# Pooling layer of a hybrid decoder step: all token tiles transposed on TensorE, and the second FFN begun on the first token tile alone

## The chip, the cores and the metric

The kernel runs on all 8 cores of one Trainium2 chip. Each core gets one prompt of 2048 positions and 16 of the 128 samples (4 positions each, 64 rows); no core talks to another. The time is that of the slowest core, in microseconds (us) on the device. Three runs of the kernel before gave 4838.81, 4840.51 and 4901.89 us; the median is 4840.51 us. The profiled execution took 4838.62 us, and its slowest core, core 3, has a span of 4837.1 us.

## What is computed

Four layers of width 1024. Each is a half-step SwiGLU FFN (inner width 2816), a token mixer, and a second half-step FFN; each of the three has an RMSNorm ahead and one behind. Only the fourth layer (index 3, the pooling mixer) and the FFN behind it matter here. Cut from the reference:

```python
def swiglu(x, w_in, w_down):
    a = x @ w_in
    gate, up = jnp.split(a, 2, axis=-1)
    return (jax.nn.silu(gate) * up) @ w_down

# layer i, kind 3: mean over the last 2/4/8/16 positions by channel group, minus x, times a 256x256 matrix per group
    f = swiglu(rmsnorm(h, g[0]), ffn_w_in[i, 0], ffn_w_down[i, 0])
    h = h + FFN_HALF * rmsnorm(f, g[1])
    m, st_d = multiscale_pool(rmsnorm(h, g[2]), buf_pool, pos0, d_w_group, d_scale)
    h = h + rmsnorm(m, g[3])
    f = swiglu(rmsnorm(h, g[4]), ffn_w_in[i, 1], ffn_w_down[i, 1])
    h = h + FFN_HALF * rmsnorm(f, g[5])
```

## The kernel before

A core makes two passes over the whole trunk: pass 1 over 1024 prompt positions and the 64 sample rows, pass 2 over the other 1024 positions. The rows are held in tiles of 128 tokens, t0 to t7, and in pass 1 the 64 sample rows as t8 (folded on 128 partitions). For matmuls with tokens as the moving side they are grouped in three wide tiles: nt0 is t0 to t2, nt1 is t3 to t5 (384 columns each), nt2 is t6 and t7 (256 columns, and t8's 64 in pass 1).

A planner writes each engine's instructions in one fixed order while the program is built. It keeps a clock of its own that only matmuls move; the elementwise work of a tile is a generator (`chain_d` in the pooling layer) that yields planned delays, and `pump` puts its next piece into the engines' streams when the planned time has come. `need(nt)` ahead of a unit forces out what the tiles of nt still have to issue. On the chip, each engine runs its stream strictly in order.

In the pooling layer `ffn_down` (called through `tok_mm`) makes the output of the first FFN tile by tile; t6 and t7 come last and are interleaved. Behind each tile `chain_d` runs: norm and residual (`post`), norm, a split in two bf16 parts, pooling as 32 small matmuls (16 for t8), an eviction by ScalarE, the 256x256 matrices as 8 matmuls, `post` again, and then `pre`: sum of squares on ScalarE (`sumsq`), an add on VectorE and a power on GpSimd (`rstd`), and in `to_xn` the normalised bf16 tile `xmb` on VectorE. This must be turned so that channels lie on partitions (`xn`). `to_xn` has two ways for it. With `dly` None it issues one DMA transpose on SyncE's queue (line 651). With a number it waits so long by the planner's clock, then makes 8 transposes of 128x128 on TensorE into one PSUM bank, and a ScalarE copy moves them to `xn`. `t.dly` is None for every tile but t7. In the pooling layer t6 and t7 take the TensorE way with 4.0, and t8 has a form of its own; t0 to t5 go through the DMA.

The FFN's first half is `ffn_in`. Its unit (q, jj, nt) is 8 matmuls for the gate and 8 for the up part of 128 inner channels of one wide tile, then Silu on ScalarE and a multiply on VectorE. Two jj share the two weight slots of pair q. Of the 11 pairs the first `lead` are walked in a special order, since the later tiles are not ready yet; their slots are given back only when nt2 has had them too. `lead` is 2 everywhere but in the FFN behind the pooling layer, where it is 3.

Weights come through a ring of 16 slots, f32 in HBM, cast to bf16 by DMAs that GpSimd issues (`w_issue`, in plan order; each waits for the matmul issued before it). In the interleaved part of `ffn_down` they are issued as soon as a slot is free.

Of the kernel before, what the change touches and what calls it, by code (L numbers as in the profile page):

```python
# [369 lines left out]
def build_program():  # L370
# [40 lines left out]
    with contextlib.ExitStack() as st:  # L411
# [164 lines left out]
        def w_get(key, shape, dt=BF16):  # L576
            k = PIDX[key]
            while WS.nxt <= k:
                w_issue()
            return A.at(slot_off(k), shape, dt), ('ws', WS.slot[k])  # L580
# [161 lines left out]
        def pre(t, gp, gpid, dly='t', gap=3.0):  # L742
            if t.fold:
                yield from pre_fold(t, gp, gpid, 2.5, 2.6)
                return
            a = sumsq(t.P, h[0:t.P, t.idx, :], [('h', t.idx)])
            yield gap
            yield from to_xn(t, a, gp, gpid, t.dly if dly == 't' else dly)
# [34 lines left out]
        def need(nt):  # L783
            for t in nt.taus:
                S.need(t.idx)
# [4 lines left out]
        def ffn_in(g_, l, s, nts, lead, gains_fn):  # L790
            MODE.chain = 'all'

            def unit(q, jj, nt):
                j = 2 * q + jj
                n = nt.n
                need(nt)
                gv, gid = w_get((g_, 'fi', l, s, q, 0), [8, 256])
                uv, uid = w_get((g_, 'fi', l, s, q, 1), [8, 256])
                ps, pids = pair('all')
                pe([I.matmul(ps[:, 0:n], lhsT=gv[:, kc, jj * 128:(jj + 1) * 128], rhs=xn[:, kc, nt.sl],  # L800
                             start=(kc == 0), stop=(kc == 7)) for kc in range(8)], 8 * MM(n), xn_ids(nt) + [gid], [pids[0]])
                pe([I.matmul(ps[:, 512:512 + n], lhsT=uv[:, kc, jj * 128:(jj + 1) * 128], rhs=xn[:, kc, nt.sl],
                             start=(kc == 0), stop=(kc == 7)) for kc in range(8)], 8 * MM(n), xn_ids(nt) + [uid], [pids[1]])
                k = nxt('sg', 3)
                p.op('act', I.activation(out=sg[k][:, 0:n], in_=ps[:, 0:n], func=AF.Silu), reads=[pids[0]], writes=[('sg', k)])
                p.op('dve', I.tensor_tensor(out=gb[:, j, nt.sl], in0=ps[:, 512:512 + n], in1=sg[k][:, 0:n], op=ALU.mult),
                     reads=[pids[1], ('sg', k)], writes=[('g', nt.idx, j)])
                S.pump()

            for ahead in (nts[:2], nts[2:]) if lead > 2 else [[nt] for nt in nts]:  # L810
                for q in range(lead):
                    for jj in range(2):
                        for nt in ahead:
                            unit(q, jj, nt)
            for q in range(lead):
                w_free((g_, 'fi', l, s, q, 0), (g_, 'fi', l, s, q, 1))
            gains_fn()
            for q in range(lead, NQ):
                for jj in range(2):
                    for nt in nts:  # L820
                        unit(q, jj, nt)
                w_free((g_, 'fi', l, s, q, 0), (g_, 'fi', l, s, q, 1))
# [683 lines left out]
        def chain_d(g_, t, ps, pids):  # L1506
# [109 lines left out]
            gf, gfid = w_get((g_, 'gpf', 0), [D], F32)  # L1616
            yield from post(t, mp, mpids, gm, gmid, False)
            yield 1.2
            yield from pre(t, gf, gfid, 4.0 if t.idx in (6, 7) else 't')

# [107 lines left out]
        for g_ in range(NG):  # L1730
            taus = [Tok(i, 128, i // 3 if i < 6 else 2) for i in range(8)]
            if g_ == 0:
                taus.append(Tok(8, 64, 2))
            taus[7].dly = 7.0
            nts = [NTile(0, 0, 384, 0, taus[0:3]), NTile(1, 384, 384, 0, taus[3:6]),
                   NTile(2, 768, 256, NS if g_ == 0 else 0, taus[6:])]
            if g_ == 0:
                load_x(0, taus[0])
                load_gain(gpre, 'gpre', 0)
                WS.limit = 2  # L1740
                w_pump(True)
                for t in taus[1:]:
                    load_x(0, t)
                gens = [chain_first(g_, t) for t in taus[0:3]]
                while gens:
                    gens = [g for g in gens if next(g, 'end') != 'end']
                WS.limit = 4
                w_pump(True)

                def more():  # L1750
                    for k in range(1, 3):
                        for i, t in enumerate(taus[3 * k:3 * k + 3]):
                            S.spawn(t.idx, chain_first(g_, t), 2.5 * i)
                        yield 7.6
                        WS.limit = 4 + 4 * k
                        w_pump(True)
                    WS.limit = len(plan)
                    w_pump()
                S.spawn('more', more())
                S.pump()  # L1760
                S.spawn('setup', setup_gen(), 45.0)
            for l in range(4):
                r0 = l * 6

                def gains_f0(r0=r0, l=l, g_=g_):
                    row_gains(r0 + 1, r0 + 2)

                def gains_f1(r0=r0, l=l, g_=g_):
                    row_gains(r0 + 5, r0 + 6 if l < 3 else (0 if g_ + 1 < NG else None))

                if g_ == 0 and l == 1:
                    S.spawn('dsmp', d_sample_gen(), 45.0)
                    S.spawn('dwgt', d_weight_gen(), 80.0)
                ffn_in(g_, l, 0, nts, 2, gains_f0)
                if g_ == 0 and l == 1:
                    S.need('dsmp')
                    S.need('dwgt')
                if l == 0:
                    S.need('setup')
                if l < 3:  # L1780
                    ffn_down(g_, l, 0, taus, spawn_f)
                    (mixer_a, mixer_b, mixer_c)[l](g_, nts, taus)
                    ffn_in(g_, l, 1, nts, 2, gains_f1)
                else:
                    d_prep(g_)
                    ffn_down(g_, l, 0, taus, lambda t, ps, pids: S.spawn(t.idx, chain_d(g_, t, ps, pids)), 6)

                    def gains_d():
                        lent_close((g_, 'lo', 0), [('lo', 0), ('lo', 1)])
                        lent_close((g_, 'hi', 0), [('hi', 0), ('hi', 1)])  # L1790
                        w_free((g_, 'dwb', 0), (g_, 'gpm', 0), (g_, 'gpf', 0))
                        gains_f1()
                    ffn_in(g_, l, 1, nts, 3, gains_d)
                if l < 3:
                    ffn_down(g_, l, 1, taus, spawn_f)
                else:
                    ffn_down(g_, l, 1, taus, lambda t, ps, pids: S.spawn(t.idx, chain_last(g_, t, ps, pids)))
# [90 lines left out]
```

How the kernel before makes its waits and increments, by code:

```python
    def _emit_waits(self, eng, deps):  # L69
        for sk in sorted(deps, key=str):
            v = deps[sk]
            if sk == ('e', eng) and eng in ('pe', 'sp'):
                continue
            if self.waited[eng].get(sk, 0) >= v:
                continue
            self.waited[eng][sk] = v
            sem = self.semh[sk]
            self.streams[eng].append(lambda e, sem=sem, v=v: e.wait_ge(sem, v))
# [26 lines left out]
    def op(self, eng, fns, reads=(), writes=()):  # L105
        writes = list(writes) + [b for b in reads if isinstance(b, tuple) and b[0] == 'ps']
        deps = self._deps(reads, writes)
        self._emit_waits(eng, deps)
        if callable(fns):
            fns = [fns]
        self.ecount[eng] += 1
        c = self.ecount[eng]
        sem = self.semh[('e', eng)]
        for f in fns[:-1]:
            self.streams[eng].append(f)
        last = fns[-1]
        self.streams[eng].append(lambda e, last=last, sem=sem: last(e).then_inc(sem, 1))
        tok = (('e', eng), c)
        self._record(tok, reads, writes)
        return tok
# [1 line left out]
    def dma(self, q, pairs, key, reads=(), writes=(), transpose=False):  # L122
# [8 lines left out]
            self.dcount[sk] += 16  # L131
            if transpose:
                self.streams[q].append(lambda e, out=out, in_=in_, sem=sem: e.dma_start_transpose(out=out, in_=in_).then_inc(sem, 16))
            else:
                self.streams[q].append(lambda e, out=out, in_=in_, sem=sem: e.dma_start(out=out, in_=in_).then_inc(sem, 16))
        tok = (sk, self.dcount[sk])
```

## Time and profile before

| | us |
|---|---|
| median of three runs | 4840.51 |
| profiled execution | 4838.62 |
| its span, core 3 | 4837.1 |
| TensorE matmul busy in the span | 4558.8 (94%) |
| TensorE idle | 268.8 |
| VectorE busy | 1709.9 (35%) |
| ScalarE busy | 1194.1 (25%) |
| GpSimd busy | 628.7 (13%) |

The page's slices show TensorE at nine tenths or more nearly throughout; 105.5 us of its 268.8 us of idle time end with a VectorE result. The chain that ended last is 85% TensorE and 5% DMA. In the views below `ps` is PSUM and `big` the one SBUF array in which all tiles live, so that a row's operands tell little but their shapes: `ps<-big 128x384` are units of the FFN's first half (128x256 or 128x320 for nt2), `128x512` its second half, `128x128` bf16 transposes and pooling, `128x16` pooling. Line 179 and line 135 are helpers that record every instruction.

### The profile page before, as it was taken

What the parts mean: (1) busy time and instruction counts of PE and PEld (TensorE: products, weight loads), DVE (VectorE), ACT (ScalarE), POOL (GpSimd) and SP (SyncE); (2) the same over time, 40 slices, a digit from 0 to 9 for tenths busy, and PEclk for the clock granted to TensorE, in tenths of its full rate; (3) what the DMA queues carried; (4) which work ended last, traced back from release to release, by engine and by line L of the source; (5) the groups of instructions that cost most, each with busy time, mean ns of one, the idle gap of its engine ahead of it and who ended that gap; (6) DMA issues with size and microseconds to landing.
All of it is one profiled execution on the core that took longest, in us unless ns stands there. A gap on an engine that the chain in (4) does not pass through costs nothing.

```text
span 4837.1 us, 81576 instructions; the slowest of 8 cores (4817.3 to 4837.1 us)
## 1 busy us (share of the span) xinstructions
PE 4558.8 (94%) x30098; PEld 2704.3 (56%) x30098; DVE 1709.9 (35%) x2946; ACT 1194.1 (25%) x2330; POOL 628.7 (13%) x1098
## 2 busy tenths in 40 slices
PE   7987999999999899996999978999999998999799
PEld 4544656555555455553646555665565654656364
DVE  2235333364232542334232334232633235232522
ACT  2123222222121421223212213121222224121321
POOL 2101111111010210112111101010110112010210
PEclk9998999999999999998999989999999999999899
DMA  8467728265363543525547275553663737536451
GB/s 166 82 100 132 129 49 146 51 111 98 54 111 58 109 88 59 101 51 77 100 103 129 53 134 88 100 100 71 104 113 54 122 56 120 88 59 113 67 95 42
DMA packets 309138, 445.43 MB, mean 92 GB/s; under 512 B 172351, under 2 KB 217599, under 8 KB 308734
## 3 DMA queue, kind: packets, MB, share of 16 engines
q0 software_dynamic: 87696, 319.79, 39.3%
q1 hardware_dynamic: 221054, 120.43, 11.8%
q8 instruction: 248, 4.06, 0.4%
q14 instruction: 140, 1.15, 0.1%
HBM read 705.68 MB, written 18.60 MB: 150 GB/s over the span
## 4 chain that ended last, share of the span: by engine, by line
PE 85%; DMA 5%; DVE 4%; issue 3%; ACT 2%; SPq 1%; POOL 0%; DVEq 0%; ACTq 0%; POOLq 0%
PE ps L179 85%; DVE big L179 4%; ACT big L179 2%; DMA big<-xg 1%; DMA big<-big 1%; DMA xg<-big 1%; DMA big<-xp 1%; SPq L135 0%; DMA big<-wst 0%; POOL big L179 0%; DMA o_sp_n<-big 0%; DVEq L78 0%; SPq L133 0%; ACTq L78 0%; POOL big L135 0%
## 5 line engine op out<-in xcount | busy, mean ns | idle before, releaser
L179 PE MATMUL ps<-big 128*128 128x384 bf16 (+9 forms) x30098 | 4558.8, 323 | 268.8 <-DVE big L179 105.5
L179 PEld LDWEIGHTS ps<-big 128*128 128x128 bf16 (+2 forms) x30098 | 2704.3, 99 | 2122.9 <-issue 359.4
L179 DVE TENSOR_TENSOR big<-ps,big 128x384 bf16<-128x384 f32 (+6 forms) x1423 | 880.5, 620 | 2010.8 <-PE ps L179 1975.5
L179 ACT ACTIVATE big<-ps 128x384 f32<-128x384 f32 (+5 forms) x1480 | 825.3, 561 | 2759.7 <-PE ps L179 2730.7
L135 POOL DMA_DIRECT2D big<-wst x608 | 327.8, 554 | 2422.6 <-PE ps L179 2410.7
L179 DVE SCALAR_TENSOR_TENSOR big<-big 128x1024 f32<-128x1024 f32 (+7 forms) x567 | 581.8, 1031 | 159.0 <-POOL big L179 95.3
L179 ACT ACTIVATE big<-big 128x1024 bf16<-128x1024 f32 (+6 forms) x403 | 335.8, 848 | 857.5 <-DVE big L179 777.0
L179 POOL TENSOR_TENSOR big<-big 128x1 f32<-128x1 f32 (+1 forms) x434 | 288.2, 665 | 1713.1 <-DVE big L179 1712.3
L179 DVE TENSOR_SCALAR big<-big 128x1 f32<-128x1 f32 (+2 forms) x432 | 77.8, 182 | 769.2 <-ACT big L179 748.6
L179 DVE TENSOR_TENSOR big<-big 128x384 bf16<-128x384 f32 (+12 forms) x116 | 77.5, 671 | 57.1 <-ACT big L179 26.8
L179 DVE SCALAR_TENSOR_TENSOR big<-big,ps 128x384 bf16<-128x384 f32 (+1 forms) x64 | 27.7, 433 | 63.6 <-PE ps L179 50.5
L179 ACT ACTIVATION_READ_ACCUMULATOR big<-ps 128x1 f32 x221 | 43.0, 195 | 0.0
L179 DVE TENSOR_TENSOR big<-big,ps 128x1024 f32<-128x1024 f32 (+1 forms) x36 | 40.7, 1130 | 5.3 <-PE ps L179 3.2
L179 ACT ACTIVATION_READ_ACCUMULATOR big<-big 128x1 f32 (+1 forms) x221 | 41.2, 187 | 0.0
L179 DVE SCALAR_TENSOR_TENSOR big<-ps,big 128x384 f32<-128x384 f32 (+2 forms) x64 | 32.3, 505 | 18.2 <-PE ps L179 16.4
L179 POOL TENSOR_SCALAR_AFFINE_SELECT big<-big 128x64 bf16<-128x64 bf16 (+7 forms) x50 | 12.6, 257 | 62.6 <-DVE big L179 57.6
L179 DVE COPY big<-big 128x2 f32<-128x2 f32 (+2 forms) x99 | 16.5, 166 | 8.1 <-PE ps L179 2.7
L179 DVE CAST big<-big 128x1024 bf16<-128x1024 f32 (+3 forms) x21 | 13.4, 637 | 3.5 <-POOL big L179 1.9
L179 DVE TENSOR_SCALAR big<-ps 128x1 f32<-128x1 f32 x24 | 3.7, 156 | 23.0 <-PE ps L179 22.6
L179 ACT ACT_TABLE_LOAD x5 | 6.4, 1283 | 17.7 <-PE ps L179 12.2
L179 DVE MEMSET big<- 128x1 f32 (+5 forms) x90 | 4.7, 75 | 3.5 <-PE ps L179 2.7
L179 DVE COPY big<-ps 128x4 f32<-128x4 f32 (+2 forms) x10 | 1.6, 161 | 0.7 <-PE ps L179 0.7
(6 smaller groups left out, 1.1 us busy)
## 6 DMA issues: line engine op xcount, KB each, us to landing
big<-wst POOLq DMA_DIRECT2D x608, 512.0 KB, 8.2
big<-gains SPq DMA_DIRECT2D x52, 512.0 KB, 5.9
big<-xg SPq DMA_DIRECT2D x48, 284.0 KB, 6.7
big<-xp SPq DMA_DIRECT2D x16, 512.0 KB, 5.3
yp<-big SPq DMA_DIRECT2D x16, 512.0 KB, 2.9
big<-xg SPq DMA_DIRECT2D x16, 283.0 KB, 9.9
xg<-big SPq DMA_DIRECT2D x32, 96.0 KB, 3.8
big<-xgs SPq DMA_DIRECT2D x12, 256.0 KB, 6.3
```

The costliest lines, as they stand in the source:

```text
L135: self.streams[q].append(lambda e, out=out, in_=in_, sem=sem: e.dma_start(out=out, in_=in_).then_inc(sem, 16))
L179: return lambda e: getattr(e, name)(*args, **kwargs)
```

## The change

Three edits, all of them in or behind the pooling layer, and so made twice in the program, once a pass.

1. `chain_d` calls `pre` with 4.0 for every tile: t0 to t5 are turned on TensorE and copied by ScalarE, as t6 and t7 were; no DMA transpose is left in the pooling layer.
2. In `ffn_in` with `lead` over 2 the first two pairs are done on nt0 alone (4 units), then on nt1 (4 units); the further pairs of the lead then alternate between nt0 and nt1, a pair at a time; nt2 comes last, as before.
3. `lead` behind the pooling layer is 4 instead of 3.

```diff
-            for ahead in (nts[:2], nts[2:]) if lead > 2 else [[nt] for nt in nts]:
-                for q in range(lead):
-                    for jj in range(2):
-                        for nt in ahead:
-                            unit(q, jj, nt)
+            if lead > 2:
+                order = [(q, nt) for nt in nts[:2] for q in range(2)]
+                order += [(q, nt) for q in range(2, lead) for nt in nts[:2]]
+                order += [(q, nt) for q in range(lead) for nt in nts[2:]]
+            else:
+                order = [(q, nt) for nt in nts for q in range(lead)]
+            for q, nt in order:
+                for jj in range(2):
+                    unit(q, jj, nt)
...
-            yield from pre(t, gf, gfid, 4.0 if t.idx in (6, 7) else 't')
+            yield from pre(t, gf, gfid, 4.0)
...
-                    ffn_in(g_, l, 1, nts, 3, gains_d)
+                    ffn_in(g_, l, 1, nts, 4, gains_d)
```

The instructions in order, engine by engine, show what this does. First SyncE's queue over the pooling layer of pass 1 (`-` is before, `+` would be the change):

```order
 L135 DMA big<-gains 128x1024 x2
-L133 DMA_TRANSPOSE big<-big 128x8x128 x4
 L135 DMA o_sp_n<-big 64x512 x2
-L133 DMA_TRANSPOSE big<-big 128x8x128 x2
 L135 DMA dhalo<-big 128x1024 x2
 L135 DMA big<-gains 128x1024 x2
```

The six transposes are gone from the queue, ahead of and behind the store of the samples' pooling state (`o_sp_n`); what else is in it keeps its order.

Next TensorE in pass 2, from the last token matmuls of `ffn_down` (`128x512`) and t5's 8 group matmuls (`128x256`) into the first units of the FFN. Before:

```order
L179 MATMUL ps<-big 128x512 x16
L179 MATMUL ps<-big 128x256 x8
L179 MATMUL ps<-big 128x512 x4
L179 MATMUL ps<-big 128x384 x64
L179 MATMUL ps<-big 128x128 x2
```

And of the change:

```order
L179 MATMUL ps<-big 128x512 x16
L179 MATMUL ps<-big 128x256 x8
L179 MATMUL ps<-big 128x128 x8
L179 MATMUL ps<-big 128x512 x8
L179 MATMUL ps<-big 128x384 x64
L179 MATMUL ps<-big 128x128 x10
```

The 8 transposes of t4 stand behind t5's group matmuls. The 64 matmuls of the next row are 4 units in both: (q0, nt0), (q0, nt1), (q0, nt0), (q0, nt1) before, with the second unit the first to want t5; all four on nt0 in the change (q0 and q1), and only then t5's 8 transposes, with the first two of t6's pooling matmuls in one row.

Last VectorE at the same place. `ps,big 128x384` is the multiply of a unit, `SCALAR_TENSOR_TENSOR` a residual, a scaling or a normalised tile, `TENSOR_SCALAR` the add of `rstd`. Before:

```order
L179 TENSOR_TENSOR big<-big 128x1024
L179 TENSOR_TENSOR big<-ps,big 128x384
L179 TENSOR_SCALAR big<-big 128x1
L179 TENSOR_TENSOR big<-ps,big 128x1024
L179 SCALAR_TENSOR_TENSOR big<-big 128x1024
L179 TENSOR_SCALAR big<-big 128x1
L179 SCALAR_TENSOR_TENSOR big<-big 128x1024
L179 TENSOR_TENSOR big<-ps,big 128x384
```

And of the change:

```order
L179 TENSOR_TENSOR big<-ps,big 128x384
L179 TENSOR_SCALAR big<-big 128x1
L179 TENSOR_TENSOR big<-ps,big 128x1024
L179 SCALAR_TENSOR_TENSOR big<-big 128x1024 x2
L179 TENSOR_TENSOR big<-big 128x1024
L179 TENSOR_SCALAR big<-big 128x1
L179 TENSOR_TENSOR big<-ps,big 128x384
L179 SCALAR_TENSOR_TENSOR big<-big 128x1024
L179 TENSOR_SCALAR big<-big 128x1
L179 SCALAR_TENSOR_TENSOR big<-big 128x1024
```

The last `SCALAR_TENSOR_TENSOR` of each makes t5's `xmb`. Before, it stands after one multiply, right behind its own add; in the change two pieces of t6's work, a second multiply, t7's residual and t7's add have come between the first multiply and it.

## Rows read from the trace of the kernel before

**Rows 1.** View of all cores: span and mean granted TensorE clock; three of eight.
```profile
core 3: 4837.1 us, clock 0.976
core 4: 4835.3 us, clock 0.977
...
core 7: 4829.3 us, clock 0.976
```
**Rows 2.** Timeline of TensorE, pass 2: start, duration, form, count [idle before <- what ended it].
```profile
4537.78 30.68 PE L179 MATMUL ps<-big 128*128 128x256 bf16 x196 [3.79 <-ACT big L179]
4593.36 15.10 PE L179 MATMUL ps<-big 128*128 128x384 bf16 x104 [24.90 <-DMA big<-big]
```
**Rows 3.** Timeline of TensorE, pass 1, the same columns.
```profile
2197.86 13.26 PE L179 MATMUL ps<-big 128*128 128x256 bf16 x104 [3.56 <-ACT big L179]
...
2220.30 16.95 PE L179 MATMUL ps<-big 128*128 128x1 f32 x126 [2.81 <-ACT big L179]
2240.91 1.08 PE L179 MATMUL ps<-big 128*64 128x256 bf16 x8 [3.66 <-DVE big L179]
2269.94 16.35 PE L179 MATMUL ps<-big 128*128 128x384 bf16 x140 [27.95 <-DMA big<-big]
...
2298.53 1.74 PE L179 MATMUL ps<-big 128*128 128x128 bf16 x15 [2.16 <-DVE big L179]
```
**Rows 4.** The chain that ended last, pass 1: start, duration, what held it.
```profile
2225.69 10.30 DMA o_sp_n<-big
...
2244.95 24.74 DMA big<-big
```
**Rows 5.** The same chain in pass 2.
```profile
4579.80 13.32 DMA big<-big
```
**Rows 6.** DMA issues, 2170 to 2216 us: op xcount, median us to landing.
```profile
big<-big SPq DMA_TRANSPOSE x4, 3.1
```
**Rows 7.** DMA issues, 2224 to 2250 us: the same, with KB each.
```profile
big<-wst POOLq DMA_DIRECT2D x8, 512.0 KB, 22.4
...
big<-big SPq DMA_TRANSPOSE x2, 25.6
```
**Rows 8.** Waits of core 7, 2200 to 2320 us: in total, times, longest.
```profile
PE ps L179 <- DMA big<-big: 17.5, 1, 17.5
```
**Rows 9.** Waits of core 4, the same stretch.
```profile
PE ps L179 <- DMA big<-big: 32.1, 1, 32.1
```
**Rows 10.** Stretches of core 3: length, busy us (instructions) PE, PEld, DVE, ACT, POOL, clock, DMA, GB/s.
```profile
4613.45:4618.65 5.20, 5.20 (x35) 3.13 (x33) 2.69 (x6) 3.02 (x6) 0.97 (x2) 1.00 0.01 3
4538.00:4545.00 7.00, 7.00 (x25) 3.15 (x24) 5.10 (x8) 3.17 (x5) 1.51 (x3) 0.60 0.23 42
4593.00:4599.00 6.00, 5.64 (x21) 2.82 (x22) 0.39 (x1) 0.49 (x1) 0.00 (x0) 0.56 0.00 0
2298.50:2298.97 0.47, 0.44 (x8) 0.47 (x9) 0.47 (x1) 0.00 (x0) 0.00 (x0) 1.00 0.00 0
```
**Rows 11.** ScalarE by form, 4500 to 4620 us: xcount | busy us, mean ns | idle before.
```profile
L179 ACT ACTIVATE big<-ps 128x1024 bf16<-128x1024 f32 x21 | 21.2, 1016 | 7.7 <-PE ps L179 6.6 <-ACT big L179 0.6
```
**Rows 12.** TensorE by form, 4621.2 to 4621.66 us, the same columns: a batch of 8 transposes.
```profile
L179 PE MATMUL ps<-big 128*128 128x128 bf16 x8 | 0.6, 219 | 0.0
```
**Rows 13.** Timeline of all engines, pass 2, the way to t5's `xmb`.
```profile
4574.47 1.27 DVE L179 SCALAR_TENSOR_TENSOR big<-big 128x1024 f32<-128x1024 f32 x1
4575.83 1.06 ACT L179 ACTIVATE big<-big 128x1024 bf16<-128x1024 f32 x1 [3.03 <-DVE big L179]
...
4578.39 1.28 DVE L179 SCALAR_TENSOR_TENSOR big<-big 128x1024 bf16<-128x1024 f32 x1 [1.15 <-POOL big L179]
```
**Rows 14.** Timeline of VectorE, pass 2, 4511 to 4517 us: `xmb` of t0.
```profile
4513.81 1.28 DVE L179 SCALAR_TENSOR_TENSOR big<-big 128x1024 bf16<-128x1024 f32 x1
```
**Rows 15.** The same view, 4536 to 4539 us: `xmb` of t2.
```profile
4536.72 1.29 DVE L179 SCALAR_TENSOR_TENSOR big<-big 128x1024 bf16<-128x1024 f32 x1
```
**Rows 16.** Timeline of TensorE: the matmuls around t4's first four of `ffn_down`.
```profile
4512.02 1.46 PE L179 MATMUL ps<-big 128*128 128x512 bf16 x6
```
**Rows 17.** The same view: the last token matmul and the FFN's first unit, pass 2.
```profile
4565.49 2.82 PE L179 MATMUL ps<-big 128*128 128x512 bf16 x16
```

## The prediction, made before the changed kernel was run

> **What bounds the kernel now.** I read the spans of the cores first, since the slowest sets the time: 4837.1 us for core 3, and cores 4 and 7 within 8 us of it [rows 1]. TensorE is busy 94% of the span, so only what makes it wait or adds to it counts. So I went through TensorE's timeline around the two places that the change touches.
>
> In pass 2 it waits twice [rows 2]: 3.79 us for ScalarE, and 24.90 us for a DMA `big<-big`, which can only be a transpose. By the order, the wait stands at the first unit on nt1, after one unit on nt0. In pass 1 there are five waits of over 2 us [rows 3]: 3.56, 2.81, 3.66, 27.95 (the DMA again) and 2.16, together 40.14. Of both passes 68.8 us, 52.9 of them for the transpose of t5.
>
> Why the transpose is late is seen in two places. In the chain it takes 24.74 us in pass 1 [rows 4] and 13.32 us in pass 2 [rows 5]. Early in the pooling layer, with little else in the DMA engines, four of them landed in 3.1 us each (median); the two issued after 2224 us took 25.6 us, beside eight weight loads of 22.4 us each [rows 6, 7]. They wait among the weight loads that the interleaved end of `ffn_down` issues at once. The chain also shows the store of `o_sp_n`, 10.30 us, ahead of t6's and t5's work: t6's `post` needs the buffer that it reads.
>
> The other cores wait likewise, but not equally: 17.5 us in pass 1 on core 7 and 32.1 us on core 4 [rows 8, 9].
>
> **Edit 1, removed.** Twelve DMA transposes, six a pass, and with them both waits for the DMA.
>
> **Edit 1, added on TensorE.** 12 times 8 transposes. Those that t6 had take 0.44 us of TensorE for 8 and the next unit follows them [rows 10]; I take 0.45 us a tile, 5.4 us in all. Singly each shows 219 ns [rows 12], but they overlap; were they paid one by one, 96 would cost 21.0 us.
>
> The Trainium skill ("TensorE: Matmul & The Clock Gate", Part 4: PE-mode transpose) gives about 275 ns for one 128x128 bf16 transpose in a kernel's context. By it the edit would add 26.4 us where I count 5.4. No batch here bears that out: the row has 8 in 0.44 us.
>
> **Edit 1, added elsewhere.** Each tile also needs a ScalarE copy. The eviction of the same 1024 columns takes 1.02 us [rows 11]: 6.1 us a pass, on an engine that is busy 25% of the span; I take it as hidden, except where it stands ahead of an item of the chain (about 1 us on t8's way in pass 1).
>
> **Edit 1, new waits.** TensorE is in order, so at each batch it stands until VectorE has made `xmb`, and everything behind it stands too: the matmuls of `ffn_down` and the pooling of the next tile. In pass 2, t0's transposes come after t4's first token matmuls, of which six matmuls around took 4512.02 to 4513.48, so that the four end at about 4513.1, while `xmb` ends at 4513.81 + 1.28 = 4515.09 [rows 14, 16]: 2.0 us of waiting. t2's `xmb` ends at 4538.01 [rows 15], where TensorE before was itself waiting until 4537.78; now it comes there with two groups of matmuls fewer done (1.7 us), so this wait becomes about 3.1 us in place of 3.79, and TensorE is some 2.6 us later than before from there on. With t3's and t4's batches it begins the FFN 3.5 us later than its 4565.7 [rows 17], at 4569.2.
>
> **Edit 2, pass 2 walked through.** A unit of 384 columns takes 2.6 us (two in 5.20 [rows 10]). Before, (q0.0, nt0) is followed by the long wait. Now four units on nt0 run from 4569.2 to 4579.6. Is t5 ready? Before, the last steps to its `xmb` were the residual at 4574.47 and the tile itself, 4578.39 to 4579.67 [rows 13]. The start of this chain moves with TensorE by 3 us at most, but the order on VectorE has got longer ahead of it: more of t6's work, one more multiply, t7's residual and t7's add, which needs a sum of squares on ScalarE in between. Item by item, with the durations of [rows 11, 13] and each in its engine's order: t5's group matmuls and t4's batch end at 4568.5. ScalarE copies t4 (to 4569.7) and sums squares for t5 and t6 (4571.7); Silu (4572.2); t7's sum (4573.2). VectorE has t5's product at 4572.1, a multiply, t7's product at 4574.7, t5's residual at 4576.0, t6's scaling at 4577.3. ScalarE makes t6's high part (4578.4) and t5's next sum (4579.4), VectorE t6's low part (4579.7), an add, a multiply (4580.6) and t7's residual (4581.9). ScalarE sums for t7 (4583.0), VectorE adds (4583.4), and t5's `xmb` runs 4583.5 to 4584.8. TensorE, done at 4579.6, waits 5.2 us. Then the transposes (0.45), t6's pooling (1.35, as 32 matmuls of it took before), in which ScalarE's copy hides, and (q0.0, nt1) at 4586.8. Before it began at 4593.36, with three units on nt0 (7.8) and t6's pooling (1.35) still to come, and ran 6 us at a clock of 0.56 [rows 10], which cost 2.6 us. So 6.6 + 7.8 + 1.4 + 2.6 = 18.4 us, less what is left of low clock after the new wait.
>
> **Pass 1.** The same, but t5's `xmb` waits for the store of `o_sp_n`, which I expect to land 1.5 us later than before, since it stands behind weight loads and not behind a transpose. t8's group matmuls now stand ahead of (q0.0, nt0), so TensorE waits some 5.9 us for them where it waited 3.66 after a unit. After that it waits 0.4 us for t5, and three times for t8's and t6's norms (4.5, 2.5 and 1.3 us), because the units' multiplies on VectorE stand between t8's steps. With 2.0, 3.1 and 2 us in the earlier part this makes 22 of 40.1.
>
> **Edit 3.** The lead keeps two more slots: 8 of FFN weights and 5 of the mixer, leaving 3 of 16 for q4 and half of q5. The burst after the lead has q4's 14 us ahead of it, and a load among others takes 22.4 us for eight in flight [rows 7], its first one far less. I count nothing. Its gain, 4 more units ahead of nt2, is nothing too: before, no wait of over 0.2 us stood at nt2.
>
> **Clock.** After the long waits the granted clock was 0.56 for 6 us, but after a wait of only 3.79 us it was 0.60 for 7 us [rows 2, 10], which is the lower of the two levels (1.2 GHz) for most of it, and cost 2.8 us. So the new waits of 5 us will cost nearly the same as those that they replace: I count 1 us of gain.
>
> **Sum, core 3.** Removed 40.1 + 28.7; left or new 22 + (2.0 + 3.1 + 5.2 = 10.3); transposes 5.4; clock 1. So 68.8 − 32.3 − 5.4 + 1 = 32.1 us. The stall of pass 1 differs by core, and in the change nothing of that difference is left, since no transpose waits for the DMA: core 7 gains 10.5 less (21.6: 4829.3 − 21.6 = 4807.7), core 4 gains 4.1 more (36.2: 4799), core 3 ends at 4805. No other core is expected above these. So the slowest is near 4807.5, 29.6 less than 4837.1. The profiled execution is 1.9 us below the median of the runs; I put the difference on the median: 4840.5 − 30 = 4810.5, say 4810 us, 0.6% less. The measurement of this kernel can tell about 2% from no change, so this is within it.
>
> **Unknown terms and their bounds.** The new wait at t5 in pass 2: from 0 (its `xmb` as before, 4579.67) to about 8 (everything ahead of it shifted by another residual and sum of squares). The waits for t8's norms: from 0 to twice what I count. Waits at the twelve batches: 0 to 3.8 each, by the longest wait for ScalarE or VectorE now [rows 2]. Low clock: 0 to 2.8 us for each of five waits. The best ends give a gain of about 45 us, the worse ones together about 10.
>
> **Rivals.**
> *The wait moves to the norms* (0.13). VectorE, ScalarE and GpSimd in turn bound the chains of t5 to t8; if each pass waits 8 us more than I count, about six more items of VectorE (1.27 each), the gain of 30 is 14: 4826. For it: the waits on VectorE in pass 1 already. Against: in pass 2 there were none but one.
> *More is gained* (0.08). The DMA engines lose six transposes in the busiest stretch, the store lands 5 us sooner (half its 10.30), t8's waits behind it shrink by 5 more, and t5's in pass 2 goes from 5.2 to nothing with its low clock (7): gain 30 + 17 = 47, 4793.
> *The transposes were not the point* (0.03). The next thing wanted at nt1 is as late: nothing gained, 5.4 us added: 4846. Against: in pass 2 t5's `xmb` was ready at 4579.67 and TensorE stood until 4593.36.
>
> The Trainium skill ("Advanced Engine Details and Errata", X-Bar Transpose (TRN2)) says that transpose DMAs are as fast as regular ones. The trace agrees in both states, 3.1 us alone and 25.6 beside loads of 22.4; it is the company that makes them late.
>
> *The other side: slower* (0.04). Every batch makes the in-order TensorE wait for `xmb`, since the planner's 4.0 us are less than the way takes. The change wins 30 with the waits that I count; it decides at 2.5 us more for each of the twelve batches, and at 3.8 more, the longest wait for ScalarE now [rows 2], the time is 4810 + 46 = 4856. Against: only t0 and t2 of pass 2 come before their `xmb` in my walk.
> *The higher price of a transpose* (0.02). If the 96 don't overlap and cost 21.0 us in place of 5.4, the time is 4810 + 15.6 = 4826.
>
> **How the numbers follow.** The forecast, a gain of 18 to 42 us (4798 to 4822), has 0.70. The range reaches from 4796 to 4830: it takes in the forecast, the rival of the norms and the higher price, 0.85, and leaves out most of the larger gain, and the two without a gain. Over 2% would be 97 us, more than all waits of the two places together, and a loss of that size needs 8 us at each batch: faster 0.01, within 2% 0.98, slower 0.01.
>
> **What would show it.** No DMA transpose in the two stretches, and no wait for a DMA at the first unit on nt1. In pass 2 a wait of 2 us before the first batch, of 3 before the third, and of 5 after four units on nt0, ended by VectorE. In pass 1 a wait of about 6 us for t8's group matmuls, ended by VectorE. 96 more matmuls, 12 more ScalarE copies. From the first pooling matmul to t6's transposes some 18 us less in each pass on core 3, and nearly the same length on all cores. Wrong would be: a wait for weights after the lead, batches that wait over 3 us each, or a stretch in pass 1 that still differs by core.

## The result, and the profile after

The two executions of the changed kernel that can be compared took 4818.48 and 4824.86 us; the ratio to the kernel before is 0.9958, 95% interval 0.9938 to 0.9977, so about 20 us less (11 to 30). (The median of all four executions is 5048.68 us, since two of them, like one of the kernel before, ran with one die at a much lower clock.) The prediction was 4810 us, a gain of 30: right in direction, in its range, 10 us too good. Four more comparable executions of the same kernel, beside six of the kernel before, gave 0.9925 (0.9904 to 0.9946), 36 us less. The two intervals overlap, so part of the difference between 20 and 36 can be chance; the rest needs explaining in both directions.

| | before | after |
|---|---|---|
| profiled execution, slowest core | 4837.1 us | 4816.9 us |
| mean of the spans of the eight cores | 4830.1 us | 4798.7 us |
| shortest to longest span | 4817.3 to 4837.1 | 4779.2 to 4816.9 |
| the two stretches, pass 1 / pass 2 | 566.8 / 510.4 us | 549.7 / 493.7 us |
| DMA packets | 309138 | 296468 |

The stretches are from layer 3's first FFN unit to the next pass or the end, mean over the cores; they contain all that the change touches. They lose 17.1 and 16.8 us, 33.9 together; core by core it is 28 us (cores 1 and 7, where the stall of pass 1 was shortest) to 41 us. Counted another way, TensorE's idle time in the two stretches fell by 41.4 us, its busy time, taken as if at full clock, grew by 6.4, and low clock cost 1.1 more (means over the cores). The mean over the cores of the whole span loses 31.4 us. The slowest core loses only 20.2, and it is another core:

The view of all cores, after:
```profile
core 2: 4779.2 us, clock 0.985
...
core 4: 4787.7 us, clock 0.981
...
core 6: 4816.9 us, clock 0.980
core 7: 4812.1 us, clock 0.981
```

TensorE's timeline of the changed kernel, core 6, pass 2 (it answers to [rows 2]):
```profile
4514.17 20.06 PE L179 MATMUL ps<-big 128*128 128x128 bf16 x160 [1.97 <-DVE big L179]
4535.09 12.27 PE L179 MATMUL ps<-big 128*128 128x128 bf16 x92 [0.86 <-DVE big L179]
4548.84 26.58 PE L179 MATMUL ps<-big 128*128 128x128 bf16 x184 [1.48 <-DVE big L179]
4579.66 22.62 PE L179 MATMUL ps<-big 128*128 128x128 bf16 x192 [4.24 <-DVE big L179]
4604.14 21.12 PE L179 MATMUL ps<-big 128*128 128x128 bf16 x149 [1.86 <-DVE big L179]
```
The 24.90 us for a DMA are gone. Each line starts with 128x128 matmuls, the batches of t0, t2, t3, t5 and t7, and each waits for VectorE's `xmb`: 10.4 us in all. That this is the forecast sum (10.3) is luck: the three waits that were forecast came to 7.1, and t3's and t7's batches, 3.3 together, were not in the list.

The same in pass 1 (it answers to [rows 3]):
```profile
2178.95 20.06 PE L179 MATMUL ps<-big 128*128 128x128 bf16 x160 [1.87 <-DVE big L179]
...
2222.95 18.34 PE L179 MATMUL ps<-big 128*128 128x1 f32 x122 [3.22 <-ACT big L179]
2242.23 3.34 PE L179 MATMUL ps<-big 128*64 128x256 bf16 x24 [0.94 <-DVE big L179]
2246.23 0.78 PE L179 MATMUL ps<-big 128*128 128x128 bf16 x10 [0.66 <-DVE big L179]
...
2257.97 9.30 PE L179 MATMUL ps<-big 128*128 128x1 f32 x66 [4.44 <-ACT big L179]
2269.84 12.73 PE L179 MATMUL ps<-big 128*128 128x128 bf16 x100 [2.57 <-DVE big L179]
2284.65 15.52 PE L179 MATMUL ps<-big 128*128 128x128 bf16 x105 [2.09 <-DVE big L179]
```
Here 18.0 us of waits are left (22 forecast), 12.3 of them for t8's sums of squares (the `128x1` lines) and for the last two batches. t5's own batch waits 0.66 us. The group matmuls of t8 waited 0.94 us, not 5.9: the second part of the store of `o_sp_n` landed 6.0 us after its issue, not 10.3 [rows 4]. This is no matter of the core: it took 5.9 to 14.2 us on the eight cores before, and 3.9 to 7.8 now. DMA issues of core 6, 2224 to 2250 us (it answers to [rows 7]; there is no transpose):
```profile
big<-wst POOLq DMA_DIRECT2D x10, 512.0 KB, 10.8
o_sp_n<-big SPq DMA_DIRECT2D x2, 128.0 KB, 5.1
```

From the first pooling matmul to t6's transposes all cores now take nearly the same: 122.8 to 126.4 us in pass 1 (132 to 147 before), 104 to 106 in pass 2 (123 to 126 before). On core 3 it is 17 and 19 us less, where some 18 were forecast for each.

Why is core 6 slow? Waits of TensorE for `xg`, the gathers of the convolution mixer of layer 0, 2500 to 3000 us (total, times, longest), first core 2, then core 6:
```profile
PE ps L179 <- DMA big<-xg: 21.2, 4, 17.4
```
```profile
PE ps L179 <- DMA big<-xg: 37.6, 3, 26.1
```
The shortest span goes with the smallest of these waits, and the two longest spans with the two largest (core 7: 34.7). This is a place that the change doesn't touch. Over both passes core 6 waited 62.3 us for gathers and core 2 42.5: that is 20 of the 38 us between their spans. The rest goes with a lower clock (0.980 against 0.985) and was not traced further. The kernel before had the same trait, in pass 1 more than in pass 2 (15.1 to 33.1 us by core, against 26.0 to 32.3): its slowest core, core 3, waited 64.2 us for gathers in all, its fastest, core 5, 41.7.

### The profile page after: what moved, and what is told of

Same layout as the page of the kernel before. It is cut to its first block, busy times and chain, and to the rows that moved or that the text cites. A ratio compares the mean times of both kernels' runs of the same rounds, so it can differ in the third digit from the quotient of the medians.

```text
span 4816.9 us, 81713 instructions; the slowest of 8 cores (4779.2 to 4816.9 us)
## 1 busy us (share of the span) xinstructions
PE 4573.1 (95%) x30194; PEld 2711.4 (56%) x30194; DVE 1710.1 (36%) x2946; ACT 1204.6 (25%) x2342; POOL 625.8 (13%) x1098
## 2 busy tenths in 40 slices
DMA packets 296468, 442.31 MB, mean 92 GB/s; under 512 B 159679, under 2 KB 204927, under 8 KB 296062
## 4 chain that ended last, share of the span: by engine, by line
PE 86%; DVE 4%; DMA 4%; issue 3%; ACT 2%; SPq 0%; POOL 0%; DVEq 0%; ACTq 0%; POOLq 0%
PE ps L179 86%; DVE big L179 4%; ACT big L179 2%; DMA big<-xg 1%; DMA big<-xp 1%; DMA xg<-big 1%; DMA big<-wst 1%; SPq L135 0%; POOL big L179 0%; DVEq L78 0%; DMA big<-big 0%; SPq L133 0%; ACTq L78 0%; POOL big L135 0%; POOLq L78 0%
## 5 line engine op out<-in xcount | busy, mean ns | idle before, releaser
L179 PE MATMUL ps<-big 128*128 128x384 bf16 (+8 forms) x30194 | 4573.1, 323 | 234.4 <-DVE big L179 126.2
L179 PEld LDWEIGHTS ps<-big 128*128 128x128 bf16 (+3 forms) x30194 | 2711.4, 100 | 2095.7 <-issue 338.1
L179 ACT ACTIVATE big<-ps 128x384 f32<-128x384 f32 (+6 forms) x1492 | 835.9, 564 | 2753.7 <-PE ps L179 2717.2
L179 DVE SCALAR_TENSOR_TENSOR big<-big 128x1024 f32<-128x1024 f32 (+8 forms) x567 | 581.9, 1031 | 162.7 <-POOL big L179 97.6
L179 DVE SCALAR_TENSOR_TENSOR big<-ps,big 128x384 f32<-128x384 f32 (+2 forms) x64 | 32.3, 505 | 18.2 <-PE ps L179 16.4
L179 POOL TENSOR_SCALAR_AFFINE_SELECT big<-big 128x64 bf16<-128x64 bf16 (+7 forms) x50 | 12.6, 257 | 62.6 <-DVE big L179 57.7
L179 ACT ACT_TABLE_LOAD x5 | 6.4, 1283 | 16.8 <-PE ps L179 12.2
```

The lines of the kernel that those rows point to most:

```text
L179: return lambda e: getattr(e, name)(*args, **kwargs)
```

## The experiments

Theory: the stall was t5's DMA transpose among the weight loads; edits 1 and 2 remove it; the gain is 31 to 35 us on the mean over the cores; what the slowest core shows of it is set by transfers elsewhere. Rivals: the order of the units carries the gain; the change slows one core; the transpose is slow by itself.

In all comparisons the figure is the **mean over the eight cores' spans**, averaged over the comparable executions, against the kernel before on the same chip: 4820.5 us (6 executions) for the first four runs, 4826.0 (11) for e5b_loads_held, n0_all_tensor, n7_lags and n8_halo_early, 4827.2 (15) for the other four. Each of these three groups ran on a chip of its own, so a comparison across groups, as that of the last four runs with n0_all_tensor, goes by the kernel before on both chips. From execution to execution the mean varies by 2 to 7 us (standard deviation), the slowest core by 2 to 18; only for the kernel before, on two of the three chips, was the slowest core the steadier of the two.

| run | mean over cores, against before | slowest core, ratio (95%) |
|---|---|---|
| e1_transposes | −28.9 | 0.9942 (0.9928 to 0.9957) |
| e2_order | −17.4 | 0.9962 (0.9946 to 0.9978) |
| e3_lead3 | −32.9 | 0.9935 (0.9920 to 0.9951) |
| again | −34.7 | 0.9925 (0.9904 to 0.9946) |
| e5b_loads_held | −20.3 | 0.9960 (0.9936 to 0.9984) |
| n0_all_tensor | +31.4 | 1.0068 (1.0048 to 1.0087) |
| n7_lags | +17.3 | 1.0036 (1.0020 to 1.0051) |
| n8_halo_early | +37.6 (one execution) | none |
| n6_five_batches | +47.5 | 1.0088 (1.0059 to 1.0118) |
| n9_loads_held | +25.9 (two executions) | none |
| n8b_halo_setup_end | +28.8 | 1.0064 (1.0033 to 1.0095) |
| n10_all | +11.6 | 1.0025 (0.9996 to 1.0055) |

### The changed kernel again

> The changed kernel once more, unchanged, beside the others on the same chip. Theory A (the gain is at the two mixers and alike on all cores, and the slowest core is picked by transfers of the convolution mixer that differ from core to core): mean over the cores 28 to 34 us under the kernel before's, slowest core 15 to 30 under, and which core is slowest changes from run to run or is one that waits longest for the convolution mixer's gathers (xg), with the stretches of the pooling mixer alike on all cores (122.8 to 126.4 us in pass 1, 104.4 to 109 in pass 2). Rival B (the change itself slows one core, core 6): core 6 is slowest again in every run, by more than 10 us over the mean, and is not so in the kernel before.

Mean over the cores −34.7, slowest core 36 us less, both a little beyond what theory A says. The slowest core was 4, 5, 5 and 6 in four executions, and core 6 was it in two of the six of the kernel before, so the rival of a slow core 6 falls. The gain of the mean was 31.4 and 34.7 us in the two places, and what the slowest showed, 20 and 36, went by how far one core stuck out over the mean: 18 us in the first profiled execution (28 in the second), 12 on average here, against 7 and 13 for the kernel before. That the gathers set it is shown by the traces in part only: the waits for them and the spans rise together over the cores (correlation 0.89 in the first profiled execution and 0.78 here, 0.55 to 0.83 in the other profiled executions on this chip, 0.66 for the kernel before), but no run here takes these waits away from the changed kernel.

### The edits apart

Edit 1 alone:
```diff
-            yield from pre(t, gf, gfid, 4.0 if t.idx in (6, 7) else 't')
+            yield from pre(t, gf, gfid, 4.0)
```


> Edit 1 alone: every tile of the pooling mixer is transposed on TensorE (lag 4.0), the next FFN keeps its old order (feature pairs in step on both token tiles, lead of three). Theory A (each edit takes away the wait it touches): no DMA transpose is left in the two mixers. The wait for t5 is moved ahead of t3's and t4's queue no more, so pass 2 loses 24.9 us on TensorE and gets back up to 13 (x5 is still 14.5 us behind the last ffn_down unit while both token tiles are wanted at once), pass 1 loses 24 to 28 and gets back the same; mean over the cores of the spans 18 to 25 us under that of the kernel before, slowest core 10 to 25 under. Rival B (the order of the units carries the gain): within 5 us of the kernel before. Rival C (edit 1 carries all of it): 31 us under on the mean, as the changed kernel.

Edits 2 and 3 alone (the order of `ffn_in` as in the change, `ffn_in(g_, l, 1, nts, 4, gains_d)`, `pre` as before):

> Edits 2 and 3 alone: two feature pairs on the first token tile before the second one is touched, lead of four, but t0 to t5 keep their DMA transposes. Theory A: two pairs on the first tile put 4 units, 10.4 us at full clock, where only 2 half-rows stood, so about 7.8 us of each pass's long wait (24 to 28 us) is filled: mean over the cores 12 to 18 us under the kernel before; a wait of 15 to 20 us stands in front of the first unit on the second token tile, ended by a DMA transpose. Rival B (the order carries the gain): 25 us or more under. Rival C: within 4 us of the kernel before.

Edits 1 and 2, with this one line back:
```diff
-                    ffn_in(g_, l, 1, nts, 4, gains_d)
+                    ffn_in(g_, l, 1, nts, 3, gains_d)
```


> Edits 1 and 2 with the lead left at three. Theory A (edit 3 is worth nothing): mean over the cores within 4 us of the changed kernel's (4798.7 in its profiled execution). Rival B (the lead of four gives t6 to t8 the time they need): in pass 1 the waits in front of the third token tile grow by up to 5 to 10 us and the mean over the cores lies 5 to 10 us above the changed kernel's, in pass 2 nothing changes.

Edit 3 is worth nothing that can be told: −32.9 against −34.7. The other two overlap: −28.9 and −17.4 alone, −34.7 together. Edit 1 alone gave more than the 18 to 25 that I expected. By stretch, mean over the cores of the profiled executions:

| | pass 1 | pass 2 |
|---|---|---|
| before | 566.8 | 510.4 |
| edit 1 | 547.9 (−18.9) | 499.2 (−11.2) |
| edits 2, 3 | 557.4 (−9.4) | 499.4 (−11.0) |
| all, again | 548.5 (−18.3) | 493.3 (−17.1) |

In pass 1 edit 1 does everything, and edit 2 on top of it nothing. Waits over 2 us around the pooling layer with edit 1 alone, core 0, first pass 1, then pass 2:
```profile
2219.65 17.21 PE L179 MATMUL ps<-big 128*128 128x1 f32 x122 [3.22 <-ACT big L179]
2248.27 6.86 PE L179 MATMUL ps<-big 128*128 128x384 bf16 x32 [5.48 <-ACT big L179]
2264.72 12.74 PE L179 MATMUL ps<-big 128*128 128x128 bf16 x100 [2.57 <-DVE big L179]
2279.55 10.64 PE L179 MATMUL ps<-big 128*128 128x128 bf16 x75 [2.09 <-DVE big L179]
```
```profile
4554.00 1.01 PE L179 MATMUL ps<-big 128*128 128x128 bf16 x8 [9.46 <-DVE big L179]
```
Pass 1 has nearly the list of the changed kernel. The 5.48 us stand at the first unit on nt1 and are for the ScalarE copy of t5's batch, which comes behind other work. ScalarE, same core, 2245.5 to 2248.4 us (the copy is the last line):
```profile
2245.62 1.39 ACT L179 ACTIVATE big<-ps 128x384 f32<-128x384 f32 x2
2246.90 0.20 ACT L179 ACTIVATION_READ_ACCUMULATOR big<-ps 128x1 f32 x1
2246.99 1.02 ACT L179 ACTIVATE big<-ps 128x1024 bf16<-128x1024 bf16 x1
```
Edit 2 does take this wait away (0.61 is left in the changed kernel), but TensorE then comes too early to t8's next sum of squares and waits 4.44 us there, where it waits 0.15 with edit 1 alone. So in pass 1 the order only moves the wait on to t8's chain. In pass 2, without t8, t5's `xmb` is late by 9.46 us and its copy by 1.3 more, and here three more units on nt0 pay: 4.24 are left. With the order alone the wait for the DMA is still there, shorter (slightly under the 15 to 20 us expected), core 0:
```profile
2269.04 16.37 PE L179 MATMUL ps<-big 128*128 128x384 bf16 x116 [14.57 <-DMA big<-big]
...
4576.83 43.43 PE L179 MATMUL ps<-big 128*128 128x384 bf16 x309 [12.88 <-DMA big<-big]
```

### Is it the company of the loads?

The kernel before, its DMA transposes and its order kept; only weight loads are held:
```diff
                 WS.slow = S.now
+                WS.cap = PIDX[(g_, 'fi', 3, 1, 2, 0)]
...
+                if WS.cap is not None and t.idx == 5:
+                    WS.cap = None
+                    WS.due = S.now + 3.0
+                    WS.slow = max(WS.slow, WS.due)
```
(`w_pump` issues nothing from `WS.cap` on; the second piece stands behind the DMA transpose in `to_xn`.)

> The kernel before with nothing of the change; only the weight loads of the next FFN are held: the four for feature pairs 0 and 1 go out at the end of ffn_down as they did, those from pair 2 on wait until t5's DMA transpose has been issued. Theory A (t4's and t5's DMA transposes are late because eight weight loads are in the DMA engines ahead of and beside them): the two transposes land in 3 to 12 us instead of 25, the waits of 24 to 28 us shrink to 8 to 15, and the mean over the cores is 15 to 32 us under the kernel before's. Rival B (a DMA transpose is slow when another runs beside it, or the wait is the norm's and not the transfer's): the two still land 20 us or more after their issue, and the kernel stays within 5 us of before. Rival C (held loads come too late): a new wait for a weight of pair 2 stands in the first units, and the gain is given back.

Mean over the cores −20.3 (−22.9 without the profiled execution, whose cores 4 to 7 took 17 to 42 us longer than its cores 0 to 3; core 0 is read below): company it is, and without it 20 to 23 of the changed kernel's 35 us are had with not one instruction more on TensorE. DMA issues in pass 2, 4552 to 4565 us, core 0:
```profile
big<-big SPq DMA_TRANSPOSE x1, 3.1
```
Alone in the engines t5's transpose takes 3.1 us, as the early ones did [rows 6]. But TensorE still waits. Timeline, same place:
```profile
4558.28 1.28 DVE L179 SCALAR_TENSOR_TENSOR big<-big 128x1024 bf16<-128x1024 f32 x1 [1.17 <-POOL big L179]
4559.69 1.23 SPq L133 DMA_TRANSPOSE big<-big  x1
...
4563.00 3.36 PE L179 MATMUL ps<-big 128*128 128x384 bf16 x10 [15.08 <-DMA big<-big]
```
The wait of 15.08 us began at 4547.92; `xmb` was written at 4559.56. So 11.6 us are the norm's way and 3.4 the transfer. The view names the DMA, since it came last. The stall had two parts: the transfer, which edit 1 takes away, and the norm, which edit 2 covers with work in pass 2. In pass 1 t5's transpose was still beside loads (12.7 us from issue to landing) and the wait was 15.4. The waits are at the upper end of the 8 to 15 expected. There is no wait for a weight in either place: rival C falls.

### The price of a batch

> The changed kernel with every token tile of every stage transposed on TensorE (lag 4.0), so that no DMA transpose is left at all: 133 more batches of eight transposes and as many more ScalarE copies, 133 DMAs fewer. Theory A (a batch costs 0.45 us on the path and DMA transposes elsewhere are hidden, in 3.1 us each): 133 times 0.45 is 60 us more on the mean over the cores, less what waits for DMA transposes are still there; 30 to 65 us over the changed kernel. Rival B (the waits that the transposes end elsewhere are as large as the batches): within 15 us. Rival C (275 ns for each transpose): 133 times 2.2 is 290 us more.

The edit drops the DMA branch of `to_xn`, so that no norm in the kernel uses it:
```diff
-            if dly is None:
...
-                return
-            yield dly
+            yield 4.0 if dly is None else dly
```
31.4 us over the kernel before, 66 over the changed one, by the kernel before on two chips (just above the 30 to 65 expected): 0.50 us for each of 133 batches, gains of ended waits and new waits included. Elsewhere the DMA transposes are nearly hidden (0 to 12.6 us of waits for them are left in the changed kernel, by core), and the move to TensorE that wins at this mixer loses at the others taken together.

This kernel is the base of the runs that follow. First, the twelve batches that the change added, five times over (`fns = fns * 5`):

> The kernel of n0_all_tensor in which the 12 batches of eight transposes that the change added (t0 to t5 of the pooling mixer, both passes) are issued five times over, with the same operands and result. Theory A (a batch costs 0.45 us on the path wherever it stands): 48 batches more, 21.6 us, of which what falls behind a wait costs nothing: 17 to 23 us on the mean over the cores, all of it in the four stages around the two pooling mixers. Rival B (the batches lie in waits that are there anyway): under 8 us. Rival C (275 ns for each transpose): 106 us.

16.1 us more for 48 batches, 0.34 us each; the stretches of the two mixers grew by 5.7 and 10.0, 15.7 together. Slightly under the 17 that I expected, far from 106. The traces split it: TensorE's busy time at full clock in the stretches grew by 20.5 us, 0.43 a batch, and 4.0 us of it fell into waits that were there anyway, 3.3 of them in pass 1. The Trainium skill ("TensorE: Matmul & The Clock Gate", Part 4: PE-mode transpose) has about 275 ns for one transpose in a kernel's context; eight in a row cost 0.43 us of TensorE here, 53 ns each, so that figure can't be multiplied by their number where they follow one another.

### The waits that are left

```diff
-            yield from pre(t, gf, gfid, 4.0)
+            yield from pre(t, gf, gfid, 6.5)
...
+                m = 3 if g_ else 2
+                order = [(q, nt) for nt in nts[:2] for q in range(m)]
```
and t8's steps later in the planner (2.2 to 5.5 and 7.0, 2.5 to 5.0).

> The kernel of n0_all_tensor with longer lags in the pooling mixer: a batch of transposes there 6.5 instead of 4.0 behind the normalised tile, t8's two sums 5.5 and 7.0 instead of 2.2 behind their squares, its own transposes 5.0 instead of 2.5; and in pass 2 three feature pairs on the first token tile ahead of the second. Theory A (the 18.0 and 10.3 us of TensorE waits that are left in the changed kernel's two stretches are there because the planner puts a step on TensorE too early): 6 to 11 us of each pass go, mean over the cores 12 to 22 us under n0_all_tensor's. Rival B (a step put later makes its successors late: the third token tile waits): within 5 us, with new waits in front of the units on the third token tile.

14.2 us under its base, 12.2 of it in the stretches. In pass 2 the longest wait left is this, core 3:
```profile
4604.88 85.33 PE L176 MATMUL ps<-big 128*128 128x128 bf16 x615 [2.54 <-DVE big L176]
```
Its waits of 0.4 us or more sum to 4.6 us in pass 2 (10.0 in the base) and 13.5 in pass 1 (19.1); on the mean over the cores TensorE's idle time in the stretches fell by 9.1 us and what low clock cost by 3.7. The edit also has a third pair on nt0 in pass 2, so the lags' own share there isn't separated. The lags on the changed kernel itself were not tried; that they would take some 14 us off it too is likely, not shown.

### The gathers of the convolution mixer

The same question for the wait that makes the cores differ: is it the loads beside it? DMA issues, changed kernel, core 6, 2840 to 2868 us:
```profile
big<-wst POOLq DMA_DIRECT2D x6, 512.0 KB, 15.7
big<-xg SPq DMA_DIRECT2D x5, 284.0 KB, 20.7
...
big<-xg SPq DMA_DIRECT2D x1, 283.0 KB, 28.2
```
Held until the convolution has used the gather (`WS.cap = PIDX[(g_, 'ao', 2)]` in pass 2, lifted in `conv_c`):

> The kernel of n0_all_tensor with one edit in pass 2's convolution mixer: the weight loads from the third one of its output projection on (six loads in the changed kernel, issued within 9 us of the gather's start) wait until the convolution's first product that needs that gather has been computed. In the changed kernel the four parts of this gather took 10, 21, 23 and 28 us on core 6 and TensorE waited 24 to 26 us for them. Theory A (the same as for the DMA transposes: what lands late does so because of the weight loads beside it, and this wait is what differs between the cores): the gather lands in 6 to 12 us, the wait shrinks to 5 to 12 us, the stage of this mixer is 10 to 18 us shorter on the mean over the cores, and its spread over the cores (17 to 20 us from shortest to longest in n0 and in the changed kernel) is under 10. Rival B (gathers are slow by themselves or by the other cores): wait and spread stay, within 3 us. Rival C (the held loads are late for the output projection): a new wait of 5 us or more in front of it.

The same gather, 2860 to 2868 us, core 0:
```profile
big<-wst POOLq DMA_DIRECT2D x2, 512.0 KB, 8.8
big<-xg SPq DMA_DIRECT2D x3, 284.0 KB, 9.5
...
big<-xg SPq DMA_DIRECT2D x1, 283.0 KB, 12.4
```
and its waits, 2840 to 2920 us:
```profile
PE ps L176 <- DMA big<-xg: 10.5, 2, 9.7
PE ps L176 <- DMA big<-wst: 7.0, 2, 4.2
```
The mechanism is shown once more: the gather lands in 12.4 us, the wait for it is 8.0 to 10.7 us on the cores where 10.4 to 24.2 stood in the base. The stage gained nothing, 181.9 us against 182.5 (four kernels with this stage untouched have 181 to 189): the held loads are now late for the output projection (1.7 to 10.1 us of waits for `wst` by core, none in the base), and they keep the next gather company, which takes 18 to 21 us. The spread of the stage over the cores shrank from 13.6 us to 10.2 only. Rival C was right on the time. The whole kernel's mean came out 5.5 us under the base's, from two executions; the stage doesn't show it, and it isn't explained.

In pass 1 the first gather stands behind four small stores of zeros. Moved into the set-up, at its start and then at its end:

> The kernel of n0_all_tensor with one transfer elsewhere put earlier: the zeros of the convolution mixer's left edge (four DMAs that took 20 to 26 us in the changed kernel, issued as the mixer began, just ahead of the stores and gathers that its first convolution waits for) go out during the set-up at the kernel's start. Theory A (the slowest core is set by how late the convolution mixer's gathers land, and these small packets are part of that in pass 1): the first wait for a gather in pass 1 (10 to 22 us by core) shrinks by 4 to 10 us, mean over the cores 4 to 10 us under n0_all_tensor's. Rival B (the gathers are late for other reasons, such as the other cores): within 3 us, same spread over the cores.

> As n8_halo_early, but the zeros of the left edge go out after the last of the set-up's steps, where nothing else is queued behind them on SP; there they stood in front of the set-up's own loads and cost 10 us in the FFN that it lies in (stage of 267.2 us became 277.4), while the convolution mixer's stage shrank by 6.1. Theory A (the small packets cost their neighbours, in either place): the first FFN's stage is back at 267 to 269, the convolution mixer's stays 4 to 8 us shorter, mean over the cores 4 to 8 us under n0_all_tensor's. Rival B (the 6.1 us were chance, as the stage varies by several us from core to core): within 2 us.

At the start they delayed a load of the set-up (`wmx`, 23.27 us in the chain that ended last), for which VectorE and then TensorE stood, core 0; the base has no such wait:
```profile
118.31 2.08 PE L176 MATMUL ps<-big 128*128 128x128 bf16 x12 [7.70 <-DVE big L176]
```
The first FFN's stage took 277.4 us instead of 267.2, the mixer's 185.5 instead of 191.6. At the end of the set-up the stage of the FFN stayed at 267 on six of the cores (cores 4 and 5 took some 36 us longer in this execution), the mixer's was 187.1; the mean over the cores moved by 2.6 (28.8 against 31.4), less than such means differ between two executions. Three of the nine executions have a core over 30 us above the mean; the other six give +24.3, 7 us under the base. For the mixer's stage the effect holds over kernels: 185 to 187 us in the three with the stores moved, 190 to 194 in four without. So some 4 to 6 us are gained there; for the span it is likely, not shown.

All three edits together:

> n7_lags, n8b_halo_setup_end and n9_loads_held in one kernel. Theory A (three separate waits): the gains add up, 14 + 6 + 14, mean over the cores 28 to 40 us under n0_all_tensor's, that is 0 to 10 us under the kernel before's although 133 batches of transposes more are computed. Rival B (they take from one another, as edits 1 and 2 of the change do): less than 24 us under n0_all_tensor's.

19.8 us under the base (31.4 to 11.6), 14.2 of which the lags gave alone. The edits on transfers added some 6, not 20: rival B on the time. That they take from one another isn't shown; the loads held gave nothing in their stage alone either.

## Where the prediction was right, and where it failed

**The stall and its removal: right.** No DMA transpose in the stretches, 96 more matmuls and 12 more ScalarE copies, no wait for weights after the lead, all cores nearly alike in both stretches (within 6 and 4 us). Forecast for core 3 was 32.1 us; its two stretches lost 32.5 (33.9 on the mean). That this is so close is in part luck, since three terms were off and cancelled: on core 3 TensorE's idle time fell by 42.9 us where the sum has 36.5, the batches took 6.3 instead of 5.4, and low clock cost 4.0 more instead of 1 less (1.1 more on the mean).

**The last step failed: "No other core is expected above these. So the slowest is near 4807.5."** I took the stall of pass 1 to be all that differs between the cores, and added up core by core. Core 3 ended at 4803.3 us where 4805 was forecast, but core 7 at 4812.1 (4807.7), core 4 at 4787.7 (4799), and core 6, which had no forecast of its own, was the slowest at 4816.9. The cores also differ by their waits for the gathers of the convolution mixer, in places that the change doesn't touch: core 6 waited 37.6 us for them in pass 2, core 2 21.2. The trace of the kernel before already had it, 41.7 to 64.2 us by core over both passes; I had neither looked at the spread elsewhere nor given it a place in the sum. The slowest of eight lies 7 to 28 us over their mean in the executions by which the change was measured. On the mean, 30 was right (31.4, 34.7); on the slowest core it came out as 20 and as 36.

**Terms that were mis-sized.** t8's group matmuls 5.9 us, measured 0.94: I expected the store of `o_sp_n` 1.5 us later, and it landed 4.3 us sooner; over the cores of six profiled executions its second part took 3.5 to 9.2 us where the pooling layer has no DMA transposes and 5.9 to 15.4 where it has them (this half of the rival "more is gained" came true). t2's batch 3.1, measured 0.86 on three cores and 0.02 to 0.03 on the others. t5's 5.2, measured 4.24: the walk over the three engines' order held within 1 us. t3's and t7's batches, 1.48 and 1.86, were not in the list. The sums: 22 forecast in pass 1 and 18.0 measured, 10.3 and 10.4 in pass 2.

**The price of the transposes.** 0.45 us a batch, by the row for eight [rows 10]. TensorE's busy time at full clock grew by 6.4 us for the twelve, 0.53 each, and by 0.43 for each of the 48 that were added in a row; so 5.4 us was 1 us short.

**Edit 2 in pass 1.** I let the same filling work in both passes. On top of edit 1 it works in pass 2 only (5.9 us; in pass 1 the stretch was 0.6 us longer with it, which is nothing), since in pass 1 TensorE then waits for t8's sum instead. The total came out right since edit 1 alone gave 18.9 in pass 1.

**Edit 3: nothing,** as forecast.

**The rivals.** The wait did move to the norms, by no more than counted. The transposes were the point, though only for the transfer's part of the wait: even quick ones leave 11.6 us for `xmb` in pass 2. That a DMA transpose is as fast as a plain transfer is shown by the rows in company only (25.6 us beside loads of 22.4 that move twice as much); no row has a plain transfer of its size alone.

## What to carry to other kernels

A transfer that is needed soon should not be issued into a burst of loads that are needed late; hold the loads or use another engine for it. Split such a wait into the part before the issue and the part after it before choosing, since the view names only the last one. In the two places tried here, holding loads back paid where nothing wanted them soon, and not where the next matmuls and the next gather met them. Two edits at one wait don't add up, and a forecast for the slowest of several cores needs a term for how far one core sticks out elsewhere.

## What was unexpected of the hardware

The same DMA transpose landed in 3.1 us alone and in 12.7 beside seven loads; one gather of 283 KB took 12.4 us beside two loads and 28.2 beside six (two kernels, two cores). How far one core sticks out over the mean differs between sets of executions of the same kernel (18 and 28 us at first, 12 on average later); why is open.
